# Band masks of dilated attention: added by matmul before the exponential, or multiplied in after it

### What does this kernel compute?

```python
DILATED_GROUPS = ((128, 1), (512, 4), (2048, 16))
...
def softmax_attend(s, v, spec):
    mx = jnp.max(s, axis=-1, keepdims=True)
    p = jnp.exp(s - mx)
    den = jnp.sum(p, axis=-1)
    o = jnp.einsum(spec, p, v) / den[..., None]
    return o, mx[..., 0] + jnp.log(den)
...
def dilated_group_prompt(q, k, v, window, dilation):
    ...
    s = jnp.einsum('brnqhd,brnkhd->brnhqk', qs, kk) * SCALE
    qi = jnp.arange(BAND_BLOCK)[:, None]
    kc = jnp.arange(2 * BAND_BLOCK)[None, :]
    dist = qi + BAND_BLOCK - kc
    band = (dist >= 0) & (dist <= n_neigh)
    blk = jnp.arange(nb)[:, None, None]
    mask = band[None] & ((blk > 0) | (kc[None] >= BAND_BLOCK))
    s = jnp.where(mask[None, None, :, None], s, NEG_INF)
    o, lse = softmax_attend(s, vv, 'brnhqk,brnkhd->brnhqd')
    ...
```

### Which lines change?

The masks are now held as 0 and 1. The mask matmuls (L1227) are gone, and the first score matmul of each head starts the accumulation. After the exponential VectorE multiplies `pt` in place by the mask, one operation per unit over 128x1024 bf16, the mask being read for both heads through a broadcast (`cut`). The value matmuls and the reuse of a `pt` buffer wait for `cut` instead of `exp`. VectorE issues the multiplies of a group, and that of the first unit of the next one, ahead of the group's emptying of `ac`.

```diff
--- before.py
+++ after.py
@@ -227,7 +227,7 @@
                 def w1_vector(dve, w):
                     w.wait_ge(*S("d_cst").total())
                     for dst, c0, n in ((mb16[:, :], 0, 512), (mb1[:, :], 512, 512), (mbp[:, :], 1024, 12)):
-                        dve.tensor_scalar(out=dst, in0=cst[:, c0:c0 + n], scalar1=30000.0, scalar2=-30000.0, op0=ALU.mult, op1=ALU.add)
+                        dve.tensor_copy(out=dst, in_=cst[:, c0:c0 + n])
                     dve.tensor_copy(out=identb[:, :], in_=cst[:, 1036:1164])
                     dve.tensor_copy(out=flagb[:, :], in_=cst[:, 1164:1172])
                     w.wait_ge(*S("d_vec").total())
@@ -1221,16 +1221,13 @@
                     if u == 0:
                         w.wait_ge(*S("d_kq%d" % par).at((hp, "q")))
                     what, i = kind(u)
-                    nm = 12 if what == "pre" else 512
-                    mb = {"pre": mbp, "r": mb16}.get(what, mb16 if u % 4 in (1, 2) else mb1)
-                    for h in range(2):
-                        pe.matmul(s[:, 512 * h:512 * h + nm], identb[:, :], mb[:, 0:nm], start=True, stop=False, skip_group_check=True)
-
+                    nth = {0: 0, 1: 0}
                     def mm(h, c0, c1, k_ap, q_ap, shape=None, **dims):
                         o = s[:, 512 * h + c0:512 * h + c1]
                         if shape:
                             o = o.rearrange(shape, **dims)
-                        return pe.matmul(o, k_ap, q_ap, start=False, stop=True, skip_group_check=True)
+                        nth[h] += 1
+                        return pe.matmul(o, k_ap, q_ap, start=nth[h] == 1, stop=True, skip_group_check=True)
 
                     heads = [(h, slice(64 * h, 64 * h + 64)) for h in range(2)]
                     if what == "r":
@@ -1273,7 +1270,7 @@
                     par = hp % 2
                     what, i = kind(u)
                     p = pt[n % 3]
-                    w.wait_ge(*S("exp").at(n))
+                    w.wait_ge(*S("cut").at(n))
                     if u == 0:
                         w.wait_ge(*S("d_v%d" % par).at((hp, "E")))
                     first = (what == "r" and u % 2 == 0) or what == "pre" or (what == "t" and (u - 17) % 4 == 0)
@@ -1337,7 +1334,7 @@
                     w.wait_ge(*S("sc_full").at(n))
                     if n >= 3:
                         w.wait_ge(*S("pv1").at(n - 3))
-                        w.wait_ge(*S("exp").at(n - 3))
+                        w.wait_ge(*S("cut").at(n - 3))
                     if kind(u)[0] == "pre":
                         act.activation(out=pt[n % 3][:, 0:24].rearrange("p (h c) -> p h c", h=2),
                                        in_=sc[n % 3][:, :].rearrange("p (h c) -> p h c", h=2)[:, :, 0:12], func=AF.Exp, scale=SCALE).then_inc(*S("exp").done(n))
@@ -1363,9 +1360,26 @@
                         dve.tensor_tensor(out=OTs[k % 2][hs, :], in0=tot[k % 3][hs, h, :], in1=rb[k % 2][hs, :], op=ALU.mult
                                           ).then_inc(*S("norm").done((k, h)))
 
+                def cut(n):
+
+                    u = units[n][1]
+                    p = pt[n % 3]
+                    w.wait_ge(*S("exp").at(n))
+                    if kind(u)[0] == "pre":
+                        v = p[:, 0:24].rearrange("p (h c) -> p h c", h=2)
+                        dve.tensor_tensor(out=v, in0=v, in1=mbp[:, :].unsqueeze(1).broadcast_to([128, 2, 12]), op=ALU.mult).then_inc(*S("cut").done(n))
+                    else:
+                        mb = mb16 if u < 16 or u % 4 in (1, 2) else mb1
+                        v = p[:, :].rearrange("p (h c) -> p h c", h=2)
+                        dve.tensor_tensor(out=v, in0=v, in1=mb[:, :].unsqueeze(1).broadcast_to([128, 2, 512]), op=ALU.mult).then_inc(*S("cut").done(n))
+
+                ahead = [0]
                 for gi, g in enumerate(groups):
                     hp, what, i = g
                     n = last_unit(g)
+                    while ahead[0] < min(n + 2, len(units)):
+                        cut(ahead[0])
+                        ahead[0] += 1
                     if what == "pre":
                         for h in range(2):
                             hs = slice(64 * h, 64 * h + 64)
```

### What does the profiler show before the change?

The page is one execution under the profiler, slowest core; times in us unless marked ns, Lnnn a source line. Parts: engine busy times, 40 slices in busy tenths (PEclk is TensorE's granted clock), DMA queues, the critical chain, the costliest instruction groups (busy, mean ns, idle before and its releaser), DMA issues. The chain is left out here.

```text
span 3513.1 us, 62971 instructions; the slowest of 8 cores (3475.5 to 3513.1 us)
## 1 busy us (share of the span) xinstructions
PE 2424.0 (69%) x20712; PEld 1555.1 (44%) x20882; DVE 1605.6 (46%) x3195; ACT 1437.0 (41%) x2608; POOL 394.4 (11%) x932
## 2 busy tenths in 40 slices
PE   0977767723555547777786841887888888888876
PEld 0543333313444443344443311665665565565544
DVE  1178878833222212344343311655555455555433
ACT  2755445421111114444553002455544455544432
POOL 0000001110000010000000000222222222222210
PEclk9999888865555558898898965999999999899987
DMA  7432233264999955444413986010000010000000
GB/s 219 154 115 68 71 107 102 92 137 76 166 167 162 163 108 186 129 133 136 136 38 103 320 231 235 7 43 25 25 25 25 31 39 30 25 25 25 27 34 11
DMA packets 128203, 347.25 MB, mean 99 GB/s; under 512 B 27454, under 2 KB 69662, under 8 KB 119084
## 3 DMA queue, kind: packets, MB, share of 16 engines
q0 software_dynamic: 22800, 134.98, 18.2%
q1 hardware_dynamic: 100476, 191.47, 16.6%
q10 hardware_dynamic: 4608, 16.78, 1.3%
HBM read 338.86 MB, written 88.56 MB: 122 GB/s over the span
## 5 line engine op out<-in xcount | busy, mean ns | idle before, releaser
L1689 PE MATMUL pg<-h2T,wg_sb 128*128 128x256 bf16 x2816 | 381.1, 280 | 147.3 <-ACT gbuf L1764 141.2
L1345 ACT ACTIVATE pt<-sc 128x1024 bf16<-128x1024 f32 x288 | 294.8, 1024 | 271.4 <-PE sc L1233 271.3
L649 DVE SCALAR_TENSOR_TENSOR cacc<-glu,caw_sb,cacc 128x512 f32<-128x512 f32 x480 | 368.6, 768 | 46.1 <-DVE cacc L649 0.9
L1693 PE MATMUL pu<-h2T,wu_sb 128*128 128x256 bf16 x2816 | 377.3, 279 | 0.0
L1842 DVE SCALAR_TENSOR_TENSOR gcv<-gbuf,fcw_sb,gcv 128x256 f32<-128x256 f32 x704 | 340.8, 484 | 74.6 <-DVE gcv L1842 0.9
L1689 PEld LDWEIGHTS pg<-h2T,wg_sb 128*128 128x128 bf16 x2816 | 271.9, 100 | 214.3 <-issue 175.0
L1663 PE MATMUL pd<-wd_sb,uT 128*128 128x512 bf16 x1376 | 310.1, 379 | 46.9 <-DVE xm L1805 45.2
L1693 PEld LDWEIGHTS pu<-h2T,wu_sb 128*128 128x128 bf16 x2816 | 281.8, 100 | 38.2
L1290 PE MATMUL ac<-pt,VW 128*128 128x128 bf16 (+3 forms) x2028 | 205.9, 235 | 115.4 <-DVE nd L1391 81.0
L340 PE MATMUL pj<-hT,win_sb 128*128 128x512 bf16 (+1 forms) x1050 | 236.6, 383 | 50.6 <-DVE hT L616 41.3
L1749 ACT ACTIVATE gcv<-gcv 128x256 f32<-128x256 f32 x352 | 146.7, 417 | 273.0 <-DVE gcv L1842 271.5
(11 more groups left out here) (270 smaller groups left out, 3605.0 us busy)
## 6 DMA issues: line engine op xcount, KB each, us to landing
xt<-xp SPq DMA_DIRECT2D x49, 512.0 KB, 7.9
KA<-ck POOLq DMA_DIRECT2D x16, 1536.0 KB, 13.2
VA<-cv POOLq DMA_DIRECT2D x16, 1536.0 KB, 24.7
xm<-xmid SPq DMA_DIRECT2D x33, 512.0 KB, 5.3
xr<-xp SPq DMA_DIRECT2D x32, 512.0 KB, 16.2
xmid<-xr ACTq DMA_DIRECT2D x32, 512.0 KB, 9.0
y<-xo SPq DMA_DIRECT2D x32, 512.0 KB, 3.0
vd<-Vst SPq DMA_DIRECT2D x72, 192.0 KB, 2.8
```

The lines of the kernel that those rows point to most:

```text
L649: dve.scalar_tensor_tensor(out=c, in0=g[:, f, k:k + cw(t)], scalar=caw_sb[:, f, k:k + 1], in1=c, op0=ALU.mult, op1=ALU.add).then_inc(*S("t ...
L1345: act.activation(out=pt[n % 3][:, :], in_=sc[n % 3][:, :], func=AF.Exp, scale=SCALE).then_inc(*S("exp").done(n))
L1689: m = pe.matmul(p[:, 0:256], wg_sb[:, c, ff * 128:(ff + 1) * 128], h[:, c, 0:256], start=(c == 0), stop=(c == 7))
L1693: m = pe.matmul(p[:, 0:256], wu_sb[:, c, ff * 128:(ff + 1) * 128], h[:, c, 0:256], start=(c == 0), stop=(c == 7))
```

### What were the times without the change?

| | |
|---|---|
| time, median of 3 runs | 3514.3 us (3509.95 to 3515.15) |
| profiled execution | 3514.95 us, span of its slowest core 3513.1 us |
| spans of the 8 cores | 3475.5 to 3513.1 us, granted clock 0.828 to 0.835 |
| busy over the span | PE 2424.0 us (69%), DVE 1605.6 us (46%), ACT 1437.0 us (41%), POOL 394.4 us (11%) |
| attention pass, 1322 to 1892 us | PE 450.0, ACT 297.1, DVE 235.1 us busy of 570; granted clock 0.86 to 1.00 by sixths |

### Did it help?

Change in run time: +1.7%.

| | before | after |
|---|---|---|
| time, median | 3514.73 us (3509.95 to 3515.91) | 3564.05 us (3560.01 to 3600.47) |
| ratio | | 1.0166, 95% interval 1.0099 to 1.0233 |
| attention pass (from the load of ScalarE's table to the start of the last exponential), mean of 8 cores | 561.8 us | 609.3 us |
| of it the six residue phases | 272.0 us | 278.5 us |
| of it the six tile phases | 270.3 us | 313.4 us |

A residue phase runs here from a head pair's first emptying of `ac` to the first in its tile groups, and a tile phase from there to the next head pair's first.

The account below looks back on a forecast made before the run. The prediction took TensorE to set the pace in the attention pass's tile groups, with VectorE receiving the new work. Tile groups +48 us and residue groups -20 us gave +28 us, none hidden: 3542 us, range 3500 to 3605.

Parts of the forecast that it names:

- The multiply's price: VectorE's mask multiply over 128x1024, ahead of every value matmul: estimated at 0.70 us, 288 times, 200 us.
- The tile groups: Four-unit groups of the attention pass, 48 of them: period from 5.8 to 6.7 to 7.0 us, +48 us in all.
- The DMA wait: In tile groups, VectorE's 2.5 us wait for the reciprocal's DMA was claimed to block multiplies too.
- The wait for an exponential: In tile groups, the three pt buffers were to leave VectorE a further wait of some 0.4 us.
- The residue groups: Two-unit groups, 48: VectorE's 2.0 us wait for TensorE becomes two multiplies, about 0.5 us less; -20 us in all.
- The clock: TensorE idling more may lower its clock and lengthen the value matmuls behind each multiply, adding some us.
- The rival on the other side: Tile groups run at VectorE's bare 5.9 us through TensorE's lighter chain: 3492 us; chance of faster 0.20.

### Why was the prediction right in direction and range, and where its terms were off?

The change made the kernel slower, 3564 us against 3515, because VectorE multiplies in program order behind the normalisation and TensorE cannot go on without the multiplies. The number that shows it: with two multiplies issued ahead of each normalisation instead of behind it, and nothing else changed, the attention pass fell from 609.3 to 551.4 us and the kernel to 3500.0 to 3503.8 us in four of five executions. And where the mask matmuls were kept, so that the clock stayed nearly that of before (0.896 against 0.907), the added multiplies alone made the pass 64 us longer (561.8 to 625.9 us). The forecast was 3542 us, within 3500 to 3605, and slower. Its reason for the tile groups was this order; that its total lies within 22 us of the measured one is in part luck, as misses within the terms cancelled. Term by term:

- The multiply's price. Forecast 0.70 us for 128x1024, from the 208 ns of a 128x96 multiply less the 0.16 us of a tiny operation (these terms give 0.67); measured 0.687 us; back to back they start 0.6 us apart. The mask's broadcast over the heads shows no price beside these terms. The Trainium skill, page "VectorE: DVE Perf Modes", section "What auto-detection actually checks", says that an operation with two source tensors runs at twice the rate if every tensor is 16-bit with step 1. This case agrees: 687 ns for 1024 columns of bf16, 686 ns for the normalisation's 512 columns read as f32. The same page of the Trainium skill, section "The TRN2 errata — SBUF-src ops pay a fixed extra latency per instruction", gives (N+151)/0.96 ns for an fp32 `tensor_tensor`. With N = 512, for 1024 columns at twice the rate, that is an estimate of 691 ns, against the 687 measured.
- The tile groups. Forecast +1.0 us for each of 48, +48 us; the tile phases grew by 43 us, which looks like a hit and is in part luck. Groups in which no normalisation falls due became shorter, 5.0 to 5.4 us from 5.8 (about 7 us less in the pass), which the forecast did not expect of any tile group. Those with one grew by 1.7 us on average, not 1.0 (about 51 us more, where +1.0 would have been 30). At the full clock they take 6.88 us, both in the few such groups of the changed kernel and in a kernel with added matmuls that hold the clock up; that is +1.07 us, inside the forecast 6.7 to 7.0 us. Most of the rest is the clock.
- The DMA wait. It was forecast to block multiplies in every tile group. But a wait of over 0.3 us had stood in only 113 of 240 tile groups with a normalisation, and after the change it stood in 42, as a longer period hides the reciprocal's way through DRAM; with neither mask matmuls nor multiplies, where the groups took about 4.5 us, it stood in 239. It stayed in 32 of the 48 first normalisations of a head pair (median period 8.24 us) and in the residue phases.
- The wait for an exponential. It was forecast as 0.4 us, for lack of a `pt` buffer. It is 1.24 us in a group at the full clock and 1.84 us in a group at a mixed clock. What was left out is TensorE's own order: the next scores stand behind the value matmuls that stand behind the first multiply, so scores (0.4 to 0.6 us) and exponential (1.02 us) come after it one by one. That the period still came out at 6.9 us is because the multiplies, back to back, take 0.6 us of VectorE and not 0.7, and the DMA wait was gone.
- The residue groups. This is the term whose sign was wrong: forecast -20 us, measured +6.5 us. These 26 us are more than the whole distance between the forecast +28 us and the measured +49, as the tile term came out 5 us lower. Three things made it. The quiet groups, in which VectorE's copies are followed by a wait for TensorE, were to gain 0.5 us each and gained 0.27 (4.24 to 3.97 us on average, 8 us in the pass), since now all of them ran at the low clock: 3.97 us is what such a group had taken at the full clock with the mask matmuls in it (3.99 us; at the low clock it had been 4.79 us). With the clock held up by added matmuls they took 3.57 and 3.32 us where it was full, the size that was forecast. The groups that wait for the reciprocal's DMA, of which the forecast only said that they would gain nothing, grew by 1.0 us each (7.84 to 8.85 us, 12 us in the pass), because two multiplies now follow that wait before the copies can. And the step from a head pair's last residue group to its first tile group grew by 0.4 us, 2.5 us in the pass.
- The clock. The forecast gave it "some us". The granted clock in the pass fell from 0.907 to 0.653. Its cost is an estimate from the periods: 7.44 less 6.88 us in 36 tile groups with a normalisation is 20 us, and 3.97 less 3.57 us in the about 34 residue groups without a long wait (five in seven of 48) is 14 us, together some 34 us. Against the kernel before, the 14 us are an upper bound, as only 118 of 240 such groups had run at the full clock there. This term was mis-sized: it hid inside the tile term, where the shorter groups without a normalisation made up for part of it, and it took nearly half of the forecast gain of the quiet residue groups.
- The rival on the other side. If the tile groups had run at VectorE's bare 5.9 us, the forecast put the time at 3492 us; its own terms (+0.1 us in 48 groups, and -20 us) give 3499. With the normalisation behind two more multiplies, in an order that the forecast did not consider, the tile groups reached 5.67 us.

Clock and order are not two causes of one rank. Held at clock 0.881 by added matmuls the pass still took 605.7 us; with the order put right it took 551.4 us at 0.714. In the tile groups the clock mostly recovered by itself once TensorE no longer stood still in each group. In the residue groups, of which about half had run at the full clock before, it is lost as soon as the mask matmuls are gone, with or without multiplies: with both left out a group still takes 3.95 us at half clock. What of the 14 us could be won back there without added work was not tried.

The Trainium skill, page "TensorE: Matmul & The Clock Gate", section "What's actually happening", says that the low clock is the default state and activity releases it. The traces agree: in the same stretch of the program the granted clock was 0.89 before, with TensorE busy 77.4 of 95 us, and 0.64 after the change, with 60.7 of 95 us.

### What carries over to other kernels?

When work moves from one engine to another in a chain, look at what else the receiving engine does in program order and put the new link ahead of what the chain does not wait for soon; here three lines of order were worth 58 us in the pass, more than the whole change. Read a stage by its kinds of group, since the mean of 6.9 us over all tile groups hid groups that became shorter and groups at two clocks. Work taken from TensorE where VectorE's copies set half the period may be paid for in clock, so price such a saving at the lower clock too.

### What did the runs show of the hardware that was not expected?

- A clock that is bought with useless matmuls can cost about what it gains: four of 128x512 in each group raised the clock of the pass from 0.653 to 0.881, and the pass went from 609.3 to 605.7 us. Tile groups with a normalisation gained (7.61 to 7.13 us on average), those without one lost (5.05 and 5.38 to 5.90 and 5.93 us).
- In the residue phase the lighter TensorE work at the low clock lasts as long as the heavier work had at the full clock (3.95 to 3.97 us against 3.99 us), so that against those groups the removal could be seen only in the granted clock, not in the time.
- In the tile phases after the change, in which TensorE stood still for 1.84 us in a group whose rows were read, the granted clock went between its two levels again and again; in those of before it stayed at the upper one.
